# Gate and up weights in single 8 KB rows instead of pairs of rows, in a streaming mixture-of-experts kernel

## What was changed

Each gate and up chunk of 128 feature rows gets a transfer of its own: 1 MB, one row of 8 KB for each partition. Its arrival is waited for and its use is counted by itself. The feature rows then stand in plain order, so the transposes of the gathered rows read 128 adjacent columns, the norm's weights for that product are the ones that were already there, and their second load and its two transposes go.

```diff
-        vec_pairs = scr[64:68, 3072:3328].rearrange("r (n b) -> r b n", b=2)
...
         def chunk_src(e, c):
             if c < 8:
-                return w_gu[0, e, c * P:(c + 2) * P, :].rearrange("(p b) n -> p (b n)", b=2)
+                return w_gu[0, e, c * P:(c + 1) * P, :]
...
         def chunk_dst(c):
-            return ring[:, c:c + 2, :].rearrange("p a n -> p (a n)") if c < 8 else ring[:, c, :]
+            return ring[:, c, :]
...
-            for c in (0,):
+            for c in (0, 1):
                 sp.dma_start(chunk_dst(c), chunk_src(0, c)).then_inc(arrived[c], 16)
...
-            for c in (2, 4):
+            for c in (2, 3, 4, 5):
...
-            for c in (6,):
+            for c in (6, 7):
                 sp.dma_start(chunk_dst(c), chunk_src(0, c)).then_inc(arrived[c], 16)

             def load_item(i, e):
-                for c in (0, 2, 4, 6, 8, 9, 10, 11):
-                    sp.wait_ge(S["chunk_used"], (i - 1) * NCHUNK + c + (2 if c < 8 else 1))
+                for c in range(NCHUNK):
+                    sp.wait_ge(S["chunk_used"], (i - 1) * NCHUNK + c + 1)
                     sp.dma_start(chunk_dst(c), chunk_src(e, c)).then_inc(arrived[c], 16)
...
-            act.dma_start(scr[64:68, 3072:3328], g_moe[0].rearrange("(r n) -> r n", n=2 * P)).then_inc(S["vec_in"], 16)
...
-            pe.transpose(SM6[:, 0:36], vec_nat, ident[0:36, 0:36])
-            for b in range(2):
-                last = pe.transpose(SM6[:, 36:44].rearrange("p (r b) -> p b r", b=2)[:, b, :], vec_pairs[:, b, :],
-                                    ident[64:68, 64:68])
-            last.then_inc(S["vecT_done"], 1)
+            pe.transpose(SM6[:, 0:36], vec_nat, ident[0:36, 0:36]).then_inc(S["vecT_done"], 1)
...
                 for k in range(KD):
-                    rows = xg.rearrange("p (c n b) -> p c b n", b=2, n=P)[:, k // 2, k % 2, :]
-                    last = pe.transpose(T_ps[:, k, :], rows, ident[:, :])
+                    last = pe.transpose(T_ps[:, k, :], xg[:, k * P:(k + 1) * P], ident[:, :])
...
-                        if k // 2 not in seen:
-                            seen.add(k // 2)
-                            pe.wait_ge(arrived[k // 2 * 2], (i + 1) * 16)
+                        if k not in seen:
+                            seen.add(k)
+                            pe.wait_ge(arrived[k], (i + 1) * 16)
...
-                    if not listed and left[1] == 0:
+                    if not listed and 1 in seen and left[0] == 0:
...
-                tt(xTm, T_ps, spread(vecT[:, V_ROWS:V_ROWS + KD], P), ALU.mult).then_inc(S["xt_ready"], 1)
+                tt(xTm, T_ps, spread(vecT[:, V_MOE:V_MOE + KD], P), ALU.mult).then_inc(S["xt_ready"], 1)
```

More of the change, by code:

```diff
@@ L96, in build @@
         esel = sb("esel", [3 * E, P], bf16)
-        vecT = sb("vecT", [P, 44])
+        vecT = sb("vecT", [P, 36])
         wsT = sb("wsT", [P, NG, P])
@@ L197, in ple_bank @@
             return bank(u % 2 if u < N_EARLY else 2 + u % 2)
-        V_MIX, V_A, V_B, V_MOE, V_PLE, V_BS, V_ROWS = 0, 8, 12, 16, 24, 32, 36
+        V_MIX, V_A, V_B, V_MOE, V_PLE, V_BS = 0, 8, 12, 16, 24, 32
         def block_at(s):
@@ L293, in _ @@
             sp.dma_start(wf[:, :, :], win_v[:, :, 2560:2568]).then_inc(S["wf_in"], 16)
-            sp.wait_ge(S["vec_in"], 112)
+            sp.wait_ge(S["vec_in"], 96)
             sp.wait_ge(S["wf_in"], 16)
@@ L706, in _ @@
             pe.wait_ge(S["consts"], 5)
-            pe.wait_ge(S["vec_in"], 112)
-            pe.transpose(SM6[:, 0:36], vec_nat, ident[0:36, 0:36])
-            for b in range(2):
-                last = pe.transpose(SM6[:, 36:44].rearrange("p (r b) -> p b r", b=2)[:, b, :], vec_pairs[:, b, :],
-                                    ident[64:68, 64:68])
-            last.then_inc(S["vecT_done"], 1)
+            pe.wait_ge(S["vec_in"], 96)
+            pe.transpose(SM6[:, 0:36], vec_nat, ident[0:36, 0:36]).then_inc(S["vecT_done"], 1)
             for j in range(NT):
@@ L1184, in _ @@
             dve.wait_ge(S["vecT_done"], 1)
-            dve.tensor_copy(vecT[:, :], SM6[:, 0:44]).then_inc(S["vecT_ready"], 1)
+            dve.tensor_copy(vecT[:, :], SM6[:, 0:36]).then_inc(S["vecT_ready"], 1)
             dve.wait_ge(S["vecT_ready"], 1)
```

## The computation

```python
xn = rms_norm(h, g_moe)                       # 512 x 1024
logits = xn @ w_router + b_router             # top 4 of 32, softmax gates
def expert(xb, e):                            # xb: the tokens routed to expert e
    g, lin = split(xb @ w_gu[e] + b_gu[e])    # w_gu[e]: 1024 x 2048, 8 MB
    g = minimum(g, 7); lin = clip(lin, -7, 7)
    return (g * sigmoid(1.702 * g) * (lin + 1)) @ w_dn[e] + b_dn[e]   # w_dn[e]: 1024 x 1024, 4 MB
h = h + sum over the 4 experts of a token of gate * expert(xn)
```

## Where the time went without the edit

| what | value |
|---|---|
| time, median of 3 (lowest to highest) | 1450.52 us (1450.45 to 1450.89) |
| profiled execution, its span | 1455.53 us, 1453.7 us |
| TensorE matmul busy | 1359.9 us, 94% |
| VectorE, ScalarE, GpSimd busy | 29%, 16%, 15% |
| moved by DMA, mean rate over the span | 453.53 MB, 312 GB/s |
| packets, of them under 8 KB | 72188, 39296 |
| gate and up loads: count, size, issue to landing | 128, 2048 KB, 18.6 us |
| down loads: count, size, issue to landing | 128, 1024 KB, 16.5 us |
| TensorE waits for gate and up weights, 350 to 1350 us; 1300 to 1360 us | 9.5 us in 6 waits; 1.3 us in one |
| ScalarE's queue, issue of the load of the norm's weights in pairs, at 3.30 us | 0.54 us |

### Its profile

How to read it: one execution, slowest core, us unless ns; L and a number is a source line. 1 busy time by engine, 2 the same in 40 slices (tenths; PEclk the granted TensorE clock), 3 DMA queues, 4 the chain that set the end, 5 groups by cost and what they waited for, 6 DMA issues and landing times.

```text
span 1453.7 us, 22178 instructions
## 1 busy us (share of the span) xinstructions
PE 1359.9 (94%) x8385; PEld 585.2 (40%) x8386; DVE 417.3 (29%) x1086; ACT 236.8 (16%) x407; POOL 224.7 (15%) x220
## 2 busy tenths in 40 slices
PE   6999998997999999999999999989889999999997
PEld 3455554553334343433334433333334433333343
DVE  3012254354422222224222222322222222422223
ACT  2022323220111111111110110201101110211121
POOL 1000010003111112111111131111211111111200
PEclk9999999997999999999999999999999999999999
DMA  9400123136999999999999999999999999999711
GB/s 311 178 1 1 33 116 109 51 155 225 370 418 378 386 417 409 404 360 416 418 418 417 391 409 422 417 418 419 411 414 399 375 374 417 412 421 408 266 56 58
DMA packets 72188, 453.53 MB, mean 312 GB/s; under 512 B 20164, under 2 KB 22100, under 8 KB 39296
## 3 DMA queue, kind: packets, MB, share of 16 engines
q1 hardware_dynamic: 50016, 431.93, 72.6%
q0 software_dynamic: 19584, 16.86, 5.2%
q10 hardware_dynamic: 2560, 4.37, 0.8%
HBM read 447.82 MB, written 28.57 MB: 328 GB/s over the span
## 4 chain that ended last, share of the span: by engine, by line
PE 65%; DVE 6%; DMA 6%; issue 3%; ACT 2%; POOL 0%; POOLq 0%; ACTq 0%; SPq 0%; DVEq 0%
PE PS L692 61%; DMA ring<-in_w_gu 5%; PE PS L1064 2%; DVE XT L1488 1%; DVE XT L1485 1%; DVE XT L1494 1%; DVE XT L1491 1%; ACT XT L639 1%; PE PS L961 1%; ACT XT L642 1%; PE PS L703 1%; DMA XS<-token_rows,scr 0%; PE PS L873 0%; DMA h<-sums 0%; DMA sums<-QK,scr 0%
## 5 line engine op out<-in xcount | busy, mean ns | idle before, releaser
L692 PE MATMUL PS<-ring,VV 128*64 128x512 f32 (+1 forms) x4096 | 574.7, 489 | 12.1 <-DMA ring<-in_w_gu 10.9
L692 PE MATMUL PS<-ring,XT 128*32 128x256 f32 (+2 forms) x2432 | 477.0, 520 | 13.9 <-ACT XT L642 12.5
L692 PEld LDWEIGHTS PS<-ring,VV 128*64 128x64 f32 (+1 forms) x4096 | 202.1, 123 | 350.6 <-issue 295.5
L692 PEld LDWEIGHTS PS<-ring,XT 128*32 128x32 f32 (+2 forms) x2432 | 184.6, 137 | 268.5 <-issue 246.8
L448 POOL DMA_INDIRECT sums<-QK,scr x64 | 100.3, 1567 | 366.9 <-ACT QK L650 335.0
L1485 DVE TENSOR_SCALAR XT<-PS 128x512 f32<-128x512 f32 x64 | 41.3, 686 | 291.4 <-PE PS L692 291.4
L639 ACT ACTIVATE XT<-XT 128x512 f32<-128x512 f32 x64 | 39.3, 631 | 509.3 <-DVE XT L1485 509.3
L1448 DVE CAST scr<-PS 128x5 bf16<-128x5 f32 x33 | 5.5, 166 | 403.3 <-PE PS L692 403.3
L431 POOL DMA_INDIRECT XS<-token_rows,scr x34 | 36.9, 1086 | 478.5 <-PE PS L961 438.6
L649 ACT ACTIVATE QK<-PS,scr 128x512 f32<-128x512 f32 x32 | 22.0, 687 | 289.9 <-PE PS L692 289.9
L692 PE MATMUL PS<-XT,ring 128*128 128x512 f32 x128 | 58.8, 604 | 0.0
(11 more groups left out here) (213 smaller groups left out, 780.3 us busy)
## 6 DMA issues: line engine op xcount, KB each, us to landing
ring<-in_w_gu SPq DMA_DIRECT2D x128, 2048.0 KB, 18.6
ring<-in_w_dn SPq DMA_DIRECT2D x128, 1024.0 KB, 16.5
ring<-in_w_in SPq DMA_DIRECT2D x5, 2048.0 KB, 16.2
ring<-in_w_ple_gate SPq DMA_DIRECT2D x1, 4096.0 KB, 16.5
h<-in_x SPq DMA_DIRECT2D x4, 512.0 KB, 5.6
ring<-in_w_out SPq DMA_DIRECT2D x1, 2048.0 KB, 20.8
VV<-in_w_out SPq DMA_DIRECT2D x2, 1024.0 KB, 7.6
token_rows<-XS ACTq DMA_DIRECT2D x4, 512.0 KB, 2.7
```

The source lines that it names most:

```text
L692: return pe.matmul(dst, lhsT, rhs, start=start, stop=stop, skip_group_check=shared)
```

## On the chip

About level: a run takes 0.34% more time than it did.

| | before | after |
|---|---|---|
| time, median (lowest to highest, runs) | 1451.37 us (1450.22 to 1455.72, 12) | 1456.23 us (1454.94 to 1460.58, 12) |
| ratio | | 1.0034, 95% interval 1.0023 to 1.0046 |
| span of the profiled execution | 1453.7 us | 1456.9 us |

The change made the kernel slower by 4.9 us. The two profiled executions are 3.2 us apart, so the traces show a part of it.

What follows compares the result with a forecast made beforehand. It took the full DMA queue of expert weights, 12 MB per item, as the bound, with TensorE level at about 95% busy. 1450.5 - 2.5 (earlier start) - 1.0 (less work left) = 1447 us, 8 in 10 within 1442.5 to 1456 us.

Steps and rivals of the forecast that it cites:

- So I take no loss: Gate and up weight stream: 8 KB pieces were to move as fast as 16 KB ones, 431 against 430 GB/s in windows.
- the strongest way to the other side: Full queue, some 970 us: an unseen 1% rate loss costs 6.5 us, time near 1453.5 us; slower overall given 0.32.
- the stream starts 2 to 3 us sooner: Refills in item 0, where the DMA share is still 0.55: single chunks free sooner than pairs, gaining 2 to 3 us.
- the DMA engines never run dry: Expert stretch, roughly 360 to 1340 us: queue taken as full throughout, from a share of 1.02 over 900 to 1100 us.
- a little less work is left behind the last arrival: End of a starved item: less work remains after its last weights land, gaining about 1 us.
- rows in plain order and 128 more issues on SyncE cost nothing: Row reads and load issues: plain order and the extra issues were to have no visible cost, as SyncE has time.
- one issue of 0.54 us fewer stands ahead of the first weight blocks: Kernel start: one 0.54 us issue ahead of the first weight blocks goes, gaining 0 to 0.5 us.

## Afterwards

### Why the prediction was wrong

It forecast 1447 us, a gain of 3.5 us, and the kernel before takes 1451.37 us and the changed one 1456.23 us, a loss of 4.9 us, just outside the range that ended at 1456 us.

**The main cause: gate and up weights in pieces of 8 KB arrive at a rate 1% lower than in pieces of 16 KB, 413 GB/s for 417, and the experts need them about as fast as they arrive.** With TensorE's gate and up products cut to a few columns, so that the stream of weights alone set the time, the kernel took 1440.7 us with 16 KB pieces and 1449.4 us with 8 KB pieces. The number of transfers did not matter: four or eight an item gave 1440.7 and 1440.5 us at 16 KB, 1449.3 and 1449.4 us at 8 KB. In the full kernel, 8 KB pieces with four transfers an item and the waits for pairs of chunks as before gave a ratio of 1.0029 (1.0015 to 1.0043), next to 1.0034 of the whole change. Whether the piece itself costs, or the 8 KB of memory in a row that it reads in place of 16 KB, was not separated.

**"So I take no loss" was the step that failed.** It compared two windows of 3 us, 430 GB/s while gate and up weights moved and 431 GB/s while down weights moved, and took from it that 8 KB pieces run as fast as 16 KB ones. Windows of that size between 700 and 772 us of the same trace go from 331 to 452 GB/s, so two of them cannot show an effect of 1%:

```profile
760.00:763.00 3.00, 3.00 (x16) 0.97 (x14) 0.00 (x0) 0.67 (x2) 0.00 (x0) 1.00 1.06 452
...
769.00:772.00 3.00, 3.00 (x35) 1.05 (x26) 0.96 (x7) 0.00 (x0) 0.89 (x1) 1.00 1.00 331
```

Over stretches of 100 to 200 us at a DMA share of 1.02 the trace after shows it: 412 and 413 GB/s for 417. From the kernels with cut products the cost of a piece is 8.7 us over 124 pair transfers (four in each of 31 refilled items) x 128 extra pieces / 16 engines = 992 pieces an engine, an estimate of 8.8 ns each, where an 8 KB piece at 413 GB/s over 16 engines lasts some 317 ns. The Trainium skill, page "DMA: Bandwidth & Descriptors", section "Why small descriptors are slow (HBM only)", tells of a fixed overhead for each packet, worked out there for 256 bytes. The runs agree in kind: each piece shows as one packet (16384 more of them with 8 KB pieces), and here the difference was still 1% of the stream's rate.

**The rival that the prediction named as the strongest way to the other side had the right mechanism.** It put a 1% loss on the two thirds of the bytes that change, 6.5 us over some 970 us of a full queue, and the time at 1453.5 us. The measured size lies on either side of its 6.5 us: the stream by itself lost 8.7 us, and the full kernel 4.9 us, because for a part of the stretch TensorE and not the stream sets the pace. The 3.5 us of gain that it took off did not come.

**That the stream starts 2 to 3 us sooner, and that this is worth 2 to 3 us: it started 1.1 us sooner, and nothing shows that it paid.** The prediction spread a pair's time evenly over its two chunks, 3.0 us each in a long item. Measured against the same item's first down issue, the first refill went out 26.2 us ahead instead of 25.1. The kernel's order of products is why: a long item uses up chunks 0 and 1 one close behind the other, so the eight refills take 18.9 us from first to last where four took 18.0; in a short item they take 13.3 us for 11.6. (A long item here is one of some 36 us, a short one of some 27 us.) And the premise "the DMA engines never run dry" was read from a share of 1.02 over 900 to 1100 us. Earlier the queue is short. From 474 to 476 us, before and after:

```profile
474.00:476.00 2.00, 2.00 (x44) 1.23 (x40) 0.00 (x0) 0.00 (x0) 0.00 (x0) 1.00 0.81 318
```

```profile
474.00:476.00 2.00, 2.00 (x44) 1.23 (x40) 0.00 (x0) 0.00 (x0) 0.00 (x0) 1.00 0.44 180
```

The landing times of the down loads before the change say the same, for issues between 340 and 640 us, 640 and 940 us, and 940 and 1080 us:

```profile
DMA to landing us min/median/max: 6.3/8.8/14.5
...
DMA to landing us min/median/max: 8.6/16.8/22.9
...
DMA to landing us min/median/max: 19.0/24.1/26.7
```

Early on TensorE sets the time: the eight items from 374 to 639 us took 33.1 us each on average, and 12 MB of weights arrive in some 31 us (an estimate, from 417 GB/s and the weights' 96% of the bytes). The ten items from 639 to 948 us, more of them short, took 30.9 us each, and the backlog grew, until after 940 us a gate and up refill (median 26.7 us to land) arrived only when TensorE already wanted it. Three long items in a row from 1074 us, 36.6 us each, then let the stream catch up, and TensorE did not wait for weights from 1080 to 1300 us. By this account a start 1 us earlier is lost where the queue runs short, which was argued and not tried by itself. A lower rate is not lost: it brings the waits earlier and makes them longer. With 8 KB pieces and the old waits TensorE waited 5.2 us for weights before 940 us, where it had not waited at all, and 21.6 us in all for 10.9.

**The finer handshake returned nothing that could be measured.** With 8 KB pieces in single transfers, going back to pair-wise waits gave a ratio of 1.0035 for 1.0034, each known to some 0.15%. The waits came in smaller portions, 17 for 6 between 940 and 1080 us, and summed to 12.6 us for 9.5. In that stretch SyncE's issues themselves were held up, by 5.0 us at most, so a chunk that came free early was not always asked for early. Those slow issues do not explain the loss: with 8 KB pieces and the old waits only 7 of 248 refills were slow to issue, and the loss was the same within the interval.

**That a little less work is left behind the last arrival, worth about 1 us: not seen.** From 1300 to 1365 us TensorE's waits for gate and up weights were 1.3 us before and 3.0 us after.

**That rows in plain order and 128 more issues on SyncE cost nothing: right as far as the runs tell, and the row order gave something that the prediction left out.** A transpose's weight load of the gathered rows took 209 ns with every second column and 141 ns with adjacent ones, and its matmul 283 and 273 ns (medians). A long item that does not wait became 0.09 us shorter (36.72 us for 36.81), a short one no shorter (26.76 us in both). The changed kernel was 0.4 us ahead of the old one at 438 us and 1.3 us at 919 us, and it is the only gain of the change that shows. Once TensorE waited for weights it was worth nothing: a lead of 2.3 us at 945 us was a lag of 1.5 us at 978 us.

**That one issue of 0.54 us fewer stands ahead of the first weight blocks, worth 0 to 0.5 us: cannot be told.** The first block load was issued at 9.71 us for 10.32, but the two full kernels with 8 KB pieces and pair-wise waits, from which that issue is gone as well, issued it at 10.59 and 10.52 us.

One thing that is no effect: TensorE's granted clock falls to about half (the 1.2 GHz level of the two) for some 3 us now and then. In the trace after it stood at 0.56 from 1210 to 1213 us, after TensorE had been busy for 1.3 of the 3 us before, and 15 down products took 5.32 us where the same ones took 3.62 us in the trace before. Summed over windows of 20 us from 340 to 1340 us, the clock fell short of its full level by 16.4 us in the trace before and by 16.0 us in the trace after. The falls stand at different items in the two, so single items differ by up to 1.7 us, but their sum explains none of the loss.

### What to carry to other kernels

Where a stream of loads is about as long as the computation it feeds, look at the landing times over the whole stretch and not only at the share of busy engines: over windows of 100 us a share of 1.0 held both where loads landed after 9 us and where they landed after 24 us, and only in the second did TensorE wait. In such a stream try the longest contiguous piece for each partition that the layout allows before splitting transfers: 16 KB pieces moved 1% more than 8 KB ones with transfers of 1 MB and of 2 MB, while finer waits gave back nothing that could be measured. Read rates for effects of 1% from windows of 100 us or more at a full queue, and check them by a kernel in which the stream alone sets the time.

### What was not expected of the hardware

- Pieces of 8 KB still cost 1% of the stream's rate against 16 KB: 413 and 417 GB/s, 8.7 us in 1440 us.
- With 8 KB pieces and a long queue SyncE's issue of a load took up to 5.36 us, where it never took more than 0.55 us in any kernel with 16 KB pieces. This did not cost time by itself.
- Doubling the transfers, 128 more, cost nothing that could be measured: 1440.5 us for 1440.7. The Trainium skill, page "DMA: Bandwidth & Descriptors", section "Anatomy of one DMA — SWDGE (gpsimd) path", gives a fixed cost of about 2 us for each DMA that GpSimd issues. No such cost adds up in these loads from SyncE's queue, which has others in flight behind each.
- With 8 KB pieces GpSimd's scatters landed sooner although the weights came later: a median of 9.7 us for 11.7 between 400 and 1300 us, and the gathers 8.5 us for 10.8. It goes with the piece and not with the count of transfers: with cut products the scatters took 14.0 and 13.1 us with 16 KB pieces and 10.0 and 9.7 us with 8 KB ones. Why was not tested.
- A float32 weight load of TensorE with a stride of two elements took 209 ns, and 141 ns with adjacent ones (medians over 264).
